# Two changes in one: adaLN weights loaded under the last expert rank with another tail order, and modulation pairs spread among the projections

**Profiler page.** One profiled execution on the slowest core, in us unless ns is written; L12 is line 12 of the kernel. 1 busy time (PEld: TensorE's weight loads), 2 busy tenths in 40 slices (PEclk: granted clock), 3 DMA queues, 4 the chain that ended last, 5 costly groups with the idle time before them and its releaser, 6 DMA issues.

```text
span 1682.2 us, 28237 instructions
## 1 busy us (share of the span) xinstructions
PE 1502.6 (89%) x9288; PEld 1228.7 (73%) x9288; DVE 896.5 (53%) x1541; ACT 709.5 (42%) x1153; POOL 118.6 (7%) x159
## 2 busy tenths in 40 slices
PE   7899997899999789998679999989999986999991
...
GB/s 345 154 76 88 64 154 298 130 173 85 122 124 175 1 257 281 336 338 323 196 256 109 68 88 51 185 115 171 130 99 119 146 106 45 282 342 338 339 250 66
DMA packets 81640, 295.34 MB, mean 176 GB/s; under 512 B 10808, under 2 KB 11112, under 8 KB 79952
## 3 DMA queue, kind: packets, MB, share of 16 engines
...
## 4 chain that ended last, share of the span: by engine, by line
PE 51%; DVE 19%; DMA 13%; ACT 6%; issue 5%; DVEq 4%; ACTq 1%; POOL 1%; SPq 0%; POOLq 0%
PE psum L968 6%; PE psum L969 6%; PE psum L970 6%; PE psum L1359 5%; DMA ring<-units_in 5%; DVE ring_lo L2220 3%; DMA rows_by_slot<-RE 3%; DVE ring_lo L2322 2%; PE psum L1481 2%; DMA ring<-units_ada 2%; PE psum L1483 2%; PE psum L1482 2%; PE psum L987 2%; PE psum L989 1%; PE psum L988 1%
## 5 line engine op out<-in xcount | busy, mean ns | idle before, releaser
L2322 DVE TENSOR_TENSOR ring_lo<-ring,u_hi 128x1024 fp32r<-128x1024 f32 x116 | 143.8, 1240 | 319.7 <-ACTq L1854 316.3
L968 PE MATMUL psum<-x_hi,u_hi 128*128 128x384 f32 x736 | 258.5, 351 | 11.5 <-DVEq L2324 5.6
L969 PE MATMUL psum<-x_lo,u_hi 128*128 128x384 f32 x736 | 249.3, 339 | 0.0
L970 PE MATMUL psum<-x_hi,ring_lo 128*128 128x384 f32 x736 | 249.2, 339 | 0.0
L1853 ACT ACTIVATE u_hi<-ring 128x1024 fp32r<-128x1024 f32 x116 | 122.8, 1058 | 272.1 <-DMA ring<-units_in 187.2
L968 PEld LDWEIGHTS psum<-x_hi,u_hi 128*128 128x128 f32 x736 | 140.6, 191 | 26.4 <-DVEq L2324 9.4
L2220 DVE TENSOR_TENSOR ring_lo<-ring,w_hi 128x1024 fp32r<-128x1024 f32 x104 | 127.4, 1225 | 54.6 <-ACTq L1758 47.1
L969 PEld LDWEIGHTS psum<-x_lo,u_hi 128*128 128x128 f32 x736 | 140.9, 191 | 1.5
L970 PEld LDWEIGHTS psum<-x_hi,ring_lo 128*128 128x128 f32 x736 | 140.6, 191 | 0.0
L1757 ACT ACTIVATE w_hi<-ring 128x1024 fp32r<-128x1024 f32 x104 | 110.3, 1061 | 43.7 <-DMA ring<-units_moe 25.6
L1130 PE MATMUL psum<-condS,cst 128*128 128x256 f32 (+1 forms) x400 | 104.3, 404 | 27.4 <-DMA X<-x_in 8.6
...
## 6 DMA issues: line engine op xcount, KB each, us to landing
...
```

Of the source, the lines that this page charges most:

```text
L968: mm(o, hi[:, c], x_hi[:, k, :], start=k == 0, stop=False)
L969: mm(o, hi[:, c], x_lo[:, k, :], start=False, stop=False)
L970: i = mm(o, lo[:, c], x_hi[:, k, :], start=False, stop=k == DT - 1)
L2322: V.tensor_tensor(ring_lo[:, slot_of(u), :], ring[:, slot_of(u), :, :].rearrange("p a b -> p (a b)"), u_hi[:, n % 2, :].bitcast(F32), ALU. ...
```

**Old kernel.**

| | us |
|---|---|
| median of 3 runs | 1686.12 |
| lowest and highest run | 1685.95, 1694.72 |
| the profiled execution | 1684.05 |
| its span | 1682.2 |
| PE busy | 1502.6 (89% of the span) |
| DVE busy | 896.5 (53%) |
| ACT busy | 709.5 (42%) |
| POOL busy | 118.6 (7%) |

**Reference program.**

```python
def modulated_input(x, mod):
    s1, sc1, g1, s2, sc2, g2 = jnp.split(mod, 6, axis=-1)
    h = layer_norm(x) * (1.0 + sc1) + s1
    return h, (g1, s2, sc2, g2)

def latent_layer(x, mod, p, ck, cv, cckv, ckrope, s0f, s0b):
    h, mods = modulated_input(x, mod)
    hy, wq, wk, wv, rq, rk, rv, rg, cq, ckv, krope, gate_cols = split_columns(h @ p['w_in'])
    y_a = hyena_mixer(hy, p)          # long convolution by Fourier transforms
    y_b = window_attention(...)
    y_c, _, _ = retention_mixer(...)
    y_d = dense_attention(...)
    return merge_and_channel_mix(x, y_a, y_b, y_c, y_d, gate_cols, mods, p)

for l in range(DEPTH):   # DEPTH = 2
    mod_ctx = (jax.nn.silu(c_ctx) @ w_ada[l] + b_ada[l])[None, None, :]
    mod_lat = (jax.nn.silu(c) @ w_ada[l] + b_ada[l])[:, None, :]
    ...
```

**Change tried.** It has these parts:

1. `MOE_SLOT` starts at slot 3, so the last expert units lie in slots 3 to 8 and slots 0 to 2 come free before rank 1. `wait_place_of_layer_before` lets SP load the next layer's first four units as soon as the expert unit that lies in that slot was read. `filling` is offset so that layer 1 passes these waits.
2. `expert_steps()`: `tr` and `dn` of rank 7 stand ahead of `gu` of rank 1, instead of between its halves.
3. Blocks 8 to 12 move ahead, to behind `rv1`, `rg0`, `rg1`, `wq` and `wk`; the others move up. Their `mod_rows` move from R1 to the end of the gates' place, so ACT's copy of block 8 waits for `fil3` and no longer for the Hyena products. `ycT` stands ahead of `gate33`. A split that stood at a gate ahead of a `p` stage (turning the probabilities) is done behind it (`SPLIT_AT`).
4. Fillers: `FILL_UNIT` is gone, and `FILL_STAGE` keeps 13 of 46 a layer.
5. DVE: the products for `rqd` and `E` move from stage `rv1` to `rg0`, and `product_c(1)` from `U1` to behind the second `ra` stage.
6. POOL: the 15 clearing DMAs move from `rs` to `ra1`.

```diff
+         ("rv1", ["rv2", "rv3"], [f"rv1{t}" for t in range(NT)]), *block(),
+         ("rg0", ["rg0", "rg1"], [f"rg0{t}" for t in range(NT)]), *block(),
          ("yv", [], ["yv0", "yv1"]),
+         ("rg1", ["rg2", "rg3"], [f"rg1{t}" for t in range(NT)]), *block(),
          ("uT", [], [f"uT{t}" for t in range(NT)]),
+         ("wq", ["wq0", "wq1"], ["wq0", "wq1"]), *block(),
+         ("wk", ["wk"], ["wk"]), *block(),
...
-        for d, b in ([(1, 0)], [(1, 1), (1, 2)], [(1, 3)])[t]:
-            s += [gate(d, b), *block()]
+        for b in ([0], [1, 2], [3])[t]:
+            s += [gate(1, b)] + (block() if b != 2 else [])
...
-            s += [gate(d, b)] + (block() if (d, b) != (3, 2) else [])
+            s += [gate(d, b)] + ([*block()] if (d, b) == (2, 2) else []) + ([mod(ADA_BLOCKS - 1)] if (d, b) == (2, 3) else [])
...
-    s += [mod(ADA_BLOCKS - 1), gate(3, 3),
-          ("ycT", [], [f"ycT{k}" for k in range(4)])]
+    s += [("ycT", [], [f"ycT{k}" for k in range(4)]), gate(3, 3)]
...
-MOE_SLOT = [(MIX_SLOTS + j) % SLOTS for j in range(SLOTS)] + list(range(SLOTS, MOE_SLOTS))
+MOE_SLOT = list(range(MIX_SLOTS - 1, MOE_SLOTS)) + list(range(MIX_SLOTS - 1))
...
-FILL_STAGE = {"hy": 2, "rg0": 6, "ro0": 3, "pB0": 9, "gate13": 3, "gate21": 3, "oD0": 3, "oD1": 3, "br0": 3, "rt": 4, "cn": 3, "m0": 4}
-FILL_UNIT, FILL_TILE, FILL_EXPERT = 1, 22, 16
+FILL_STAGE = {"rg0": 2, "pB0": 4, "rt": 4, "cn": 3}
+FILL_TILE, FILL_EXPERT = 22, 16
...
-    s += [("gu", LAST, 0), ("tr", before), ("dn", before), ("gu", LAST, 1)]
+    s += [("tr", before), ("dn", before), ("gu", LAST, 0), ("gu", LAST, 1)]
...
+        def wait_place_of_layer_before(eng, l, s):
+
+            r, j = EXPERT_UNITS[max(i for i, u in enumerate(EXPERT_UNITS) if expert_slot(u) == s)]
+            if j < 3:
                 eng.wait_ge(gu_used, nth(l, gu_used, 3 * ORDER.index(r) + j + 1))
             else:
                 job = step_jobs(("gu", r, 0))[-1] if j == 3 else last_down(r)
+                eng.wait_ge(filled[bank(job)], filling(l, job) - JOBS_LAYER[bank(job)])
...
-                    if int(job[1:]) < ADA_FIRST:
-                        fill(job, FILL_UNIT, slice(256, 512), free=False)
...
-                        act.wait_ge(Yc_ready, nth(l, Yc_ready, 2))
-                        act.wait_ge(Ys_ready, nth(l, Ys_ready, 2))
+                        job = f"fil3{FT - 1}1"
+                        act.wait_ge(filled[bank(job)], filling(l, job))
```

85 lines of the change are left out of this document (43 added, 42 removed).

**Effect.** New time over old: 0.9761, so faster.

| | before | changed |
|---|---|---|
| median, us | 1690.32 (4 runs) | 1649.55 (4 runs) |
| lowest and highest, us | 1685.95, 1694.72 | 1644.48, 1657.27 |
| profiled execution, us | 1684.05 | 1651.21 |
| its span, us | 1682.2 | 1649.3 |
| granted clock, mean | 0.961 | 0.952 |

The ratio is 0.9761, with a 95% interval of 0.9727 to 0.9795: the change makes the kernel 2.0 to 2.7% faster. The prediction said 1642 us, 7.6 us under the median, and its range (1626 to 1668) holds it. Executions of the changed kernel spread over 13 us, so a stretch of a few us must be read with care.

The account below looks back on a forecast made before the run. PE, busy 89% of the span, was taken as the bound: 1684.05 less 3 (start), 28 (mixers), 10 (turn and layer 1's tail) and 3 (layer 2's tail) gives 1640.05; runs' median 2.1 higher, so 1642 us, range 1626 to 1668.

Parts of the forecast that it names:

- the mixers: Hyena filters to branch products, both layers: fewer fillers and waits, less 3 us a layer of new waits, give 28 us.
- the turn: Between the layers: early loads and no fillers bring `hT` earlier; 10 us off, 4.3 of them the tail's.
- the tail: End of the experts: rank 7's earlier `dn` brings the last sums 4.3 us earlier in layer 1, 3 in layer 2.
- The unit waits: PE's waits for modulation units in the mixers: 6.3 us go in layer 1, 2.3 in layer 2.
- New waits: Mixers: softmax stages with less cover and the ring of four cost 3 us a layer, without a row in the traces.
- The return of 0.7 us at the third head: Mixers, beside the gain at `ro0`: 0.7 us comes back because `product_c(1)` now stands in DVE's way.
- The ACT gap: Turn: ACT's 6.83 us of idle time ahead of its copies stays whole, so copies begin at about 856.3 us.
- The rival in which ACT's idle time vanishes: Turn, start and mixers gain more: 9 us at turn and start, 6 in the mixers, so 1627 us; chance 0.09.
- The start: Start of the kernel: 16 fillers that delay slot reads and next loads go; 3 us off, between 0 and 7.
- The slow rival: Mixers: without fillers, projections after pauses run at the low clock, up to 1742 us; chance 0.04.
- The rival that fillers only covered waits: Whole kernel: PE waits just as long without fillers; mixers give only 10 us, total 1668 us; chance 0.20.
- The ring as the bound: Mixers: pairs among projections wait for ring slots, 15 of 18 us are lost again, about 1683 us; chance 0.05.

Follow-up runs that it names:

- e2: The kernel before with part 4 alone, the removed fillers gone and nothing else changed: 1702.39 us, ratio 1.0095.
- e11: The changed kernel with part 5 undone, DVE's old order back: 1675.87 us, ratio 0.9918 to the kernel before.
- e12: The kernel before with parts 4 and 5 alone, fillers gone and DVE's new order: 1685.50 us, ratio 0.9973.
- e3: The kernel before with part 6 alone, the 15 clearing DMAs moved from `rs` to `ra1`: 1686.17 us, ratio 0.9990.
- e5: The changed kernel with only the fillers at the start of a layer put back: 1656.64 us, ratio 0.9805 to the kernel before.
- e7: The changed kernel with a layer's first four units loaded only after rank 1's last `dn`: 1652.46 us, ratio 0.9787 to the kernel before.
- e10: The changed kernel with block 8 moved from behind `rv1` to behind `rg0`: 1656.43 us, ratio 0.9829 to the kernel before.

**Why the prediction was right or wrong.**

**The total.** Forecast -44 us, between the profiled executions as between the medians. Measured -32.8 between the profiled executions and -40.8 between the medians. The right case was named, and the mixers carried it, as argued. But the turn and the tail gave less than half of their 13 us, and the sum of the mixers came out although its main step was wrong. That is partly luck.

**Mixers.** The forecast was 28 us, measured 25.5. The unit waits went from 6.3 us to none (forecast: to about 1). But the working booked each filler as its own time back: 2.7 at `rg0`, 2.0 at `gate13`, 2.17 at `gate21`, 1.46 at `br0`. e2 shows this step as wrong. Without a shorter pause the fillers' time comes back as waits and a low clock, and 16 us more. In the changed kernel, too, layer 1's other products take 7.5 us more than before, which the working had only at `gate13`. By the profiles, DVE's order gives 5 to 15 us in layer 1 and 8 to 9 in layer 2 when it comes with the fillers' removal (e11, e12), where 2.7 and 1.8 us were written beside it. Part 3, with parts 1, 2 and 6, gives up to another 13 to 16 us a layer in the mixers (e12 against the changed kernel); part 6 alone gave nothing there (e3). The profiled executions of e11 and e12 were the slowest of their kernels, so what is read from them is an upper bound. The unit waits of 6.3 us were booked as time back as well; e3 took 5 us of them away, and others took their place. The parts do not add up: removing the fillers is +16 us in the old order and about -20 us in the new one.

**New waits.** 3 us a layer were allowed without a place. They came as 3.2 us at `sD0`, from a split ahead of the rope, which the forecast didn't name, and as 3.1 and 1.3 us at `pB0`, which it had costed at nothing together with the fillers there. The return of 0.7 us at the third head was right (0.95).

**The tail.** The last sums 6 us behind the first `dn`: 6.1, right. Wrong was the price ahead of it: rank 1's `dn` was to come 0.7 us later. By the means of all runs it comes 2.3 us later, so the term is about 2 us a layer instead of 4.3 and 3.

**The turn.** The ACT gap was kept whole, rightly: copies 38.0 us behind the last sum, forecast 38.1. From copies to `hT` the forecast had 4.2 us, "PE's columns without the 3.78 us of fillers". It was 7.4, since the columns run at the low clock (6.98 us instead of 3.98). That is not simply for want of the fillers ahead of them: in e5 these are there, and the columns take 6.83. So `hT` came 45.4 us behind the last sum, not 42. The eight loads at 1.4 to 1.6 us each were right, but the early ones gave nothing (e7). What goes with the shorter turn is that the last load is issued ahead of the store of X (e5). The rival in which ACT's idle time vanishes falls.

**The start.** Forecast -3, measured -0.4, within the bounds 0 to 7. The columns take 6.99 us instead of 3.63 here too. What the forecast left out is ACT's rounding of the second input unit. It, and not PE, held the modulated input in all five executions with these fillers. It begins when its load is there, at 41 to 49 us in the fourteen profiled executions, without an order between those with the fillers (41.2 to 43.6) and those without (40.7 to 48.8).

**The rivals.** The slow rival (PE's clock) was priced for the whole change and given 0.04. For the fillers alone it is what happens, and 0.04 was too little for a rule that the prediction itself had seen at `gate13`. It was wrong for the change because DVE's order and part 3 came with it (e11, e12); the clock over layer 1's mixers fell only to 0.95, above the 0.93 named as the point of failure. In e2 it was 0.93 in both layers. The rival that fillers only covered waits is half right: in e2 the waits came back (9 to 10 us a layer), but the fillers had also held the clock. The ring as the bound was seen only in e10, 2 us where two pairs stand in a row.

**Open.** Why rank 1's `dn` comes 2.3 us later in the new tail order, how the 13 to 16 us a layer of part 3 divide among the pairs' places, the splits' places and `ycT`, and whether the store of X is what delays the last unit at the turn.
